# Opening of a two-block kernel: twelve modulation tiles as columns on TensorE, and another order of the first transfers

## Chip, core and metric

The kernel runs on one core of a Trainium2 chip. The metric is the device time of one execution in microseconds. Before the change it is 3318.84 us, the median of 3 runs (3318.71 to 3322.62).

## The reference

The reference computes two blocks, one behind the other, in float32. The first block (two layers of feed-forward, gated convolution, recurrence, pooling, cross attention) turns x into the input of the second one. The second block also has a context branch, which needs nothing of x: it starts from ctx and two condition vectors. This branch opens the kernel, and the change is in its first steps:

```python
mod  = silu(c)     @ ada_w[i] + ada_b[i]      # 6 x 1024 numbers: sh1, sc1, g1, sh2, sc2, g2
modc = silu(c_ctx) @ ada_w[i] + ada_b[i]
hc = rms_norm(xc, norm1_gain[i]) * (1 + csc1) + csh1
qc, kc, vc = project_qkv(hc, w_qkv[i], ...)
```

The modulation of one layer is 48 tiles of 128 numbers for each of the two condition vectors. The first 12 tiles (shift 1 and half of scale 1) and the next 4 (the other half of scale 1) must be there before `hc`.

## The kernel before

Five engines each run a list of their own; they meet in semaphores. SyncE (SP) and GpSimd (POOL) each have a queue of transfers; both feed the same 16 DMA engines. A chunk is a [128, 1024] float32 weight tile of 512 KB. `wring` is a ring of WR = 4 chunks: `load` (L486) waits on `chunk_done` until PE has freed the slot, and `chunk_loads` issues a run of such loads. PE takes a chunk with `chunk(s)`, which waits for `weights_in[s]`.

Opening, layer 0, in the order of each engine:

- SP (L482 to L529): the small table `second`; chunks 0 to 3 into `wring`; chunks 4 to 7 into the upper four places of `rows` (semaphores `early_in`); all of `consts` (ident, mean_d, rot, cos, sin, iota and others; 840 KB); ctx_t (1024 KB); chunks 8 to 11; `first`; `subk`; then 12 QKV chunks and what follows.
- POOL (L678 to L685): c_rows (both condition vectors copied to all partitions, 1024 KB) and the first four of 36 row tiles `ada_rows`, at once. The fifth waits for the end of chunk 7's product and for the landing of chunk 11; from the ninth on each waits for DVE.
- PE (L1397 to L1404): `ada_row_half(h)` forms 512 modulation numbers as rows. The stationary operand is two columns of silu(c) (`cond`), the weight chunk streams through as 512 moving columns, and the result is [2, 512]. ACT copies it to SBUF (`ada_row_take`), and `ada_columns(h)` (L803) turns it into columns with four small matmuls against `ident`. `rms` (L780) is the mean of squares of ctx. The order is: halves 0 and 1, their columns, rms, half 2, its columns, `qkv(0)` (L750 is its matmul).
- ACT (L2074 to L2088): silu of `cond`; silu of `c_rows`; copies of halves 0 and 1; squares of ctx; square root; copy of half 2; `modulate`, which makes `hc`; then the epilogues of `qkv`.
- DVE (L2906 to L2914): `ada_tiles(4)` does four modulation tiles by itself, each as two products with accumulation (L2269) over a row tile; `rms(ctx_t)` (reciprocal L2281 and scaling L2284); waits for `ada_done`; `modulation` (L2249) adds the bias; `gain` (L2256). The other 32 row tiles are done in pieces beside the attention.

Behind the projection follow two rows of layer 1's modulation (L813), the context attention (L1071, L1083, L1092), its output (L737), the expert scores (L1198, L1227), and then the first block. PE waits for `subk` before the scores; `lower_bounds` on DVE (L2868) waits for `first` and `consts`.

Of the kernel before, what the change touches and what calls it, by code (L numbers as in the profile page):

```python
# [22 lines left out]
ACT = mybir.ActivationFunctionType  # L23
AX = mybir.AxisListType.X

P = 128
D = 1024
KT = D // P
# [106 lines left out]
assert sum(MIX_SUMS) + FF_SLOTS == SLOTS  # L135

CONSTS = dict(ident=128, mean_d=128, rot=128, cos=256, sin=256, iota=16, rcount=512, restart=256)
FIRST = dict(ln_g=32, ln_b=32, conv_w=6, lb=4, omlb=4, norm_g=4, pool_scale=2, pool_w=256)
SECOND = dict(ada_b=L * 48, gain1=L * 8, gain2=L * 8, q_gain=L, k_gain=L, sinks=8, c=16)  # L140
# [64 lines left out]
def program(nc, a, out):  # L205

    with ExitStack() as ctx:
        def sems(names):
            return [ctx.enter_context(nc.semaphore(n)) for n in names.split()]
# [25 lines left out]
        (cs_done, cmax_done, cexp_done, cprob_done, cpt_done, cpt_taken, co_done, co_taken) = sems(  # L235
            "cs_done cmax_done cexp_done cprob_done cpt_done cpt_taken co_done co_taken")

        (c_silu, c_rows_in, c_rows_silu, ada_used, ada_taken, ada_done, mods_done, gains_done, early_part_done) = sems(
            "c_silu c_rows_in c_rows_silu ada_used ada_taken ada_done mods_done gains_done early_part_done")
        (sq2_done, ms2_done, std2_done, norm2_done, mod2_done) = sems(  # L240
            "sq2_done ms2_done std2_done norm2_done mod2_done")

# [237 lines left out]
        def _(eng):  # L480
# [7 lines left out]
            def chunk_loads(src, at, n, first=0):  # L488

                turns = n // WR  # L490
                per = {f"weights_{s}": 16 for s in range(WR)}
                if turns > 2:
                    with sp.loop(turns, chunk_done=WR, **per) as i:
                        for s in range(WR):
                            load(s, src[bass.ds(i * WR + (at + s), 1), :, :].rearrange("a p c -> (a p) c"))
                else:
                    for j in range(n):
                        load((first + j) % WR, src[bass.ds(at + j, 1), :, :].rearrange("a p c -> (a p) c"))
# [6 lines left out]
                    a["ffn"][bass.ds(tile, 1), part, :, :].rearrange("a p c -> (a p) c")).then_inc(  # L505
                    ff_in[part][ft % 2], sp.adds(ff_in[part][ft % 2], 16))

            chunk_loads(a["second_w"], 0, WR)
            for s in range(WR):
                eng.dma_start(rows[:, GR - WR + s, :], a["second_w"][WR + s]).then_inc(early_in[s], 16)  # L510
            eng.dma_start(consts[:, 0:n_consts], a["consts"]).then_inc(consts_in, 16)
            eng.dma_start(ctx_t, a["ctx_t"]).then_inc(ctx_in, 16)
            chunk_loads(a["second_w"], 2 * WR, FIRST_ADA - 2 * WR)
            eng.dma_start(first, a["vecs1"]).then_inc(first_in, 16)
            eng.dma_start(subk, a["subk"]).then_inc(subk_in, 16)

            def mod_row_loads(i):
                chunk_loads(a["second_w"], LAYER_1 + WR * ROW_AT[i], WR)

            chunk_loads(a["second_w"], FIRST_ADA, QKV_CHUNKS)  # L520
            mod_row_loads(0)
            mod_row_loads(1)
            chunk_loads(a["second_w"], FIRST_ADA + QKV_CHUNKS, WO_CHUNKS)
# [125 lines left out]
        def _(eng):  # L649
# [25 lines left out]
                                    rows_in[s], po.adds(rows_in[s], 16))  # L675

            eng.dma_start(c_rows, a["c_rows"]).then_inc(c_rows_in, 16)  # L678
            for j in range(ROW_TILES):
                if j == URGENT_TILES:  # L680
# [38 lines left out]
        def _(eng):  # L719
# [3 lines left out]
            def chunk(s):  # L723

                eng.wait_ge(weights_in[s], pe.next(weights_in[s], 16))
                return wring[:, s, :]
# [54 lines left out]
                return ins  # L781

            def ada_row_half(h):

                for s in range(WR):
                    if h == 1:
                        eng.wait_ge(early_in[s], 16)
                        w = rows[:, GR - WR + s, :]
                    else:  # L790
                        w = chunk(s)
                    for k in range(2):
                        ins = mm(ps_b[0:2, h % 2 * 512:(h % 2 + 1) * 512], cond[:, 4 * s + 2 * k:4 * s + 2 * k + 2],
                                 w[:, k * 512:(k + 1) * 512], start=s + k == 0, stop=(s, k) == (WR - 1, 1))
                    if h != 1:
                        ins.then_inc(chunk_done, pe.adds(chunk_done))
                if h == 1:
                    ins.then_inc(early_part_done, pe.adds(early_part_done))

            def ada_columns(h):  # L800
                eng.wait_ge(ada_taken, pe.next(ada_taken))
                for q in range(4):
                    ins = mm(ps_d[:, h * 8 + 2 * q:h * 8 + 2 * q + 2], ada_row[h % 2][0:2, q * P:(q + 1) * P],  # L803
                             ident[0:2, 0:2], start=True, stop=True)
                ins.then_inc(ada_done, pe.adds(ada_done))

            def mod_row_part(bank, s0, s1):

# [585 lines left out]
            eng.sem_inc(up_done, AHEAD["up_done"])  # L1394
            eng.sem_inc(down_done, AHEAD["down_done"])
            eng.wait_ge(c_silu, pe.next(c_silu))
            ada_row_half(0)  # L1397
            ada_row_half(1)
            eng.wait_ge(consts_in, 16)
            ada_columns(0)  # L1400
            ada_columns(1)
            rms()
            ada_row_half(2)
            ada_columns(2)  # L1404
            qkv(0)
            qk_stats(4, 3, False)
            pe.skip(qk_std_done, 1)
# [2 lines left out]
            attention([0, 1], False)  # L1410
            acc_groups(o_t)
            eng.wait_ge(subk_in, 16)
            peer_scores()

# [240 lines left out]
        def _(eng):  # L1656
            ac = Lane(eng)

            def act(out, in_, func, **k):
                return nc.scalar.activation(out, in_, func, **k)  # L1660
# [393 lines left out]
                    at = begin + sum(after[:10])  # L2054
                gelus(at, N_PAIRS)

            def ada_row_take(h):
                if h == 1:
                    eng.wait_ge(early_part_done, ac.next(early_part_done))
                else:  # L2060
                    eng.wait_ge(chunk_done, ac.next(chunk_done, WR))
                act(ada_row[h % 2][0:2, :], ps_b[0:2, h % 2 * 512:(h % 2 + 1) * 512], ACT.Copy).then_inc(
                    ada_taken, ac.adds(ada_taken))

            def peer_gelu():
                eng.wait_ge(dots_done, ac.next(dots_done))
                act(wts[:, :], dots[:, :], ACT.Gelu_apprx_tanh).then_inc(gelu_done, ac.adds(gelu_done))
# [5 lines left out]
            at = sc_["c"][0]  # L2073
            act(cond[:, :], second[:, at:at + 2 * KT], ACT.Silu).then_inc(c_silu, ac.adds(c_silu))  # L2074

            eng.wait_ge(c_rows_in, 16)
            act(c_rows, c_rows, ACT.Silu).then_inc(c_rows_silu, ac.adds(c_rows_silu))

            ada_row_take(0)
            ada_row_take(1)  # L2080
            eng.wait_ge(ctx_in, 16)
            eng.wait_ge(eps_set, ac.next(eps_set))
            squares(ctx_t)
            deviation()
            ada_row_take(2)
            eng.wait_ge(gains_done, ac.next(gains_done))
            modulate(0, 0, 1)
            qkv(0, 0)  # L2088
# [149 lines left out]
        def _(eng):  # L2238
# [39 lines left out]
            def rms(src, cols=ALL):  # L2278
                n = cols.stop - cols.start
                eng.wait_ge(std2_done, ve.next(std2_done))  # L2280
                V.reciprocal(std[:, cols], std[:, cols]).then_inc(dve_step, ve.adds(dve_step))  # L2281
                eng.wait_ge(dve_step, ve.now(dve_step))
                for j in range(4):
                    V.tensor_tensor(h2[:, 2 * j:2 * j + 2, cols], src[:, 2 * j:2 * j + 2, cols],  # L2284
                                                         bcast(std[:, cols].unsqueeze(1), 2, n), ALU.mult).then_inc(
                                                             norm2_done, ve.adds(norm2_done))
# [616 lines left out]

            for t in pool_s:
                V.memset(t, 0.0).then_inc(dve_step, ve.adds(dve_step))
            eng.wait_ge(c_rows_silu, 1)  # L2906
            ada_tiles(URGENT_TILES)
            ve.skip(chunk_done, FIRST_ADA - WR)
            rms(ctx_t)
            eng.wait_ge(ada_done, ve.next(ada_done, FIRST_ADA // WR))  # L2910
            modulation(0, 0, FIRST_ADA, ps_d[:, 0:2 * FIRST_ADA].rearrange("p (j w) -> p j w", w=2))
            modulation(0, FIRST_ADA, 16, ada_cols[:, 0:URGENT_TILES, :])
            gain(0, 0)
# [415 lines left out]
def laid_out(x):  # L3329
# [4 lines left out]
    def fm_chunks(w):  # L3334
        return w.reshape(KT, P, -1, P).transpose(2, 1, 0, 3).reshape(-1, P, D)
# [4 lines left out]
    def ada_chunks(w):  # L3340
        return w.reshape(4, 2, P, -1, 512).transpose(3, 0, 2, 1, 4).reshape(-1, P, D)
# [4 lines left out]
    def act(v):  # L3346
        return v.T.reshape(KT, P, T).transpose(1, 0, 2)

    ffn, mixw, secw = [], [], []
    for l in range(L):  # L3350
        for w in ("ffn1", "ffn2"):
            ffn.append(np.stack([fm_chunks(x[w + "_gate"][l]), fm_chunks(x[w + "_up"][l]),
                                 x[w + "_down"][l].reshape(FT, P, D)], 1))
        cb, cc, ch, rq, rf, ri, rg, pu = np.split(x["w_in"][l], np.cumsum([256, 256, 256, 512, 512, 512, 512]), axis=1)
        ca_v, ca_k = tm_chunks(x["ca_v"][l]), fm_chunks(x["ca_k"][l])
        mixw += [ca_v[:2], fm_chunks(rf), fm_chunks(rq), tm_chunks(ri), fm_chunks(ch), fm_chunks(cc), fm_chunks(cb),
                 fm_chunks(pu), fm_chunks(rg), ca_v[2:6], ca_k[:6], fm_chunks(x["w_out"][l]), ca_k[6:],
                 fm_chunks(x["ca_q"][l]), ca_v[6:], fm_chunks(x["ca_o"][l])]
        if l == 0:
            secw.append(ada_chunks(x["ada_w_2"][0][:, :FIRST_ADA * P]))  # L3360
        else:
            secw.append(ada_chunks(x["ada_w_2"][l]))
        secw += [fm_chunks(x["w_qkv_2"][l][:, 1024:1280]), tm_chunks(x["w_qkv_2"][l][:, 1280:]),
                 (ada_chunks if l else fm_chunks)(x["w_qkv_2"][l][:, :1024]), fm_chunks(x["w_o_2"][l]), fm_chunks(x["peer_w_q_2"][l])]
# [41 lines left out]
```

## Time and profile before

| | value |
|---|---|
| median of 3 runs | 3318.84 us |
| span of the profiled execution | 3334.9 us |
| PE busy | 3099.1 us, 93% |
| DVE busy | 2123.1 us, 64% |
| ACT busy | 952.4 us, 29% |
| POOL busy | 1205.9 us, 36% |
| transfers | 1160.93 MB, mean 348 GB/s |

All of it is one profiled execution on the core that took longest, in us unless ns stands there. A gap on an engine that the chain in (4) does not pass through costs nothing.

```text
span 3334.9 us, 39746 instructions
## 1 busy us (share of the span) xinstructions
PE 3099.1 (93%) x13271; PEld 2203.7 (66%) x13281; DVE 2123.1 (64%) x4271; ACT 952.4 (29%) x2463; POOL 1205.9 (36%) x1129
## 2 busy tenths in 40 slices
PE   8899999999999999999999999977998999987777
PEld 5588888877887888887887755533545765542224
DVE  6677777765556456865555697577565587587544
ACT  2220011121001002221002364334446364443333
POOL 1002544343443442343440044444444044444332
PEclk9999999999999999999999999999999999999999
DMA  8587988788998996788996699999999699999998
GB/s 346 177 296 280 370 349 304 266 329 303 356 352 332 368 348 231 242 324 310 374 355 210 212 420 420 419 419 404 405 421 421 264 418 420 420 419 422 422 421 353
DMA packets 251172, 1160.93 MB, mean 348 GB/s; under 512 B 27160, under 2 KB 34680, under 8 KB 184976
## 3 DMA queue, kind: packets, MB, share of 16 engines
q0 software_dynamic: 152784, 825.30, 61.5%
q1 hardware_dynamic: 98192, 333.71, 27.8%
q8 instruction: 80, 1.31, 0.2%
q14 instruction: 68, 0.56, 0.0%
q10 hardware_dynamic: 48, 0.05, 0.0%
HBM read 1157.85 MB, written 1.10 MB: 348 GB/s over the span
## 4 chain that ended last, share of the span: by engine, by line
PE 66%; DMA 16%; DVE 7%; ACT 4%; issue 2%; POOL 0%; another core or an unknown queue 0%; SPq 0%; ACTq 0%; DVEq 0%; POOLq 0%
PE ps_b L1434 18%; PE ps_a L1369 13%; DMA ring<-in_peer_uv,idx 10%; PE ps_a L1442 9%; PE ps_b L750 6%; PE ps_a L737 5%; DMA arena<-in_peer_uv,idx 4%; ACT arena L1660 3%; DVE ring L2777 2%; PE ps_b L1198 2%; PE ps_b L759 1%; PE ps_b L1139 1%; PE ps_b L1191 1%; DMA ring<-in_ffn 1%; PE ps_a L1191 1%
## 5 line engine op out<-in xcount | busy, mean ns | idle before, releaser
L1369 PE MATMUL ps_a<-ring,arena 128*128 128x512 f32 x1728 | 819.4, 608 | 137.3 <-ACT arena L1660 136.7
L712 POOL DMA_INDIRECT ring<-in_peer_uv,idx x448 | 489.6, 1093 | 908.7 <-PE ps_a L1369 627.4
L2777 DVE SCALAR_TENSOR_TENSOR ring<-ring,h_tm 128x1024 f32<-128x1024 f32 x448 | 546.6, 1222 | 383.5 <-DMA ring<-in_peer_uv,idx 378.1
L672 POOL DMA_INDIRECT ring<-in_peer_uv,idx_now x512 | 569.5, 1112 | 425.5 <-DVE arena L2605 156.9
L1369 PEld LDWEIGHTS ps_a<-ring,arena 128*128 128x128 f32 x1728 | 307.9, 191 | 570.9 <-ACT arena L1660 300.6
L1434 PE MATMUL ps_b<-x_t,ring 128*128 128x256 f32 x2816 | 623.6, 380 | 2.5 <-ACT x_t L1660 0.8
L1434 PEld LDWEIGHTS ps_b<-x_t,ring 128*128 128x128 f32 x2816 | 532.5, 190 | 82.7 <-issue 4.7
L1660 ACT ACTIVATE arena<-ps_b 128x256 f32<-128x256 f32 (+3 forms) x214 | 101.6, 476 | 1271.2 <-PE ps_b L1434 779.4
L1442 PE MATMUL ps_a<-arena,ring 128*128 128x256 f32 x1408 | 318.7, 379 | 0.0
L2605 DVE SCALAR_TENSOR_TENSOR arena<-ring,h_tm 128x1024 f32<-128x1024 f32 x256 | 299.5, 1220 | 25.2 <-DMA ring<-in_peer_uv,idx_now 17.5
L1442 PEld LDWEIGHTS ps_a<-arena,ring 128*128 128x128 f32 x1408 | 267.2, 190 | 39.6 <-issue 3.5
L1660 ACT ACTIVATE wts<-dots 128x1 f32<-128x1 f32 (+1 forms) x514 | 103.6, 202 | 604.9 <-DVE ring L2777 516.6
L2944 DVE SCALAR_TENSOR_TENSOR arena<-ps_b,arena 128x256 f32<-128x256 f32 x88 | 37.3, 424 | 337.9 <-PE ps_b L1434 184.6
L1660 ACT ACTIVATE arena<-consts,wts 128x128 f32<-128x128 f32 x512 | 205.5, 401 | 74.9 <-PE ps_a L1369 29.6
L750 PE MATMUL ps_b<-x_t,wring 128*128 128x256 f32 x896 | 197.8, 381 | 6.6 <-ACT x_t L1660 6.6
L2614 DVE SCALAR_TENSOR_TENSOR arena<-ring,stage,arena 128x1024 f32<-128x1024 f32 x160 | 194.8, 1277 | 1.5 <-DMA ring<-in_peer_uv,idx_now 1.4
L750 PEld LDWEIGHTS ps_b<-x_t,wring 128*128 128x128 f32 x896 | 166.7, 190 | 34.1 <-issue 8.1
L737 PE MATMUL ps_a<-arena,wring 128*128 128x256 f32 (+1 forms) x896 | 175.0, 358 | 6.9 <-issue 3.8
L737 PEld LDWEIGHTS ps_a<-arena,wring 128*128 128x128 f32 x896 | 154.7, 195 | 28.2 <-issue 8.6
L1660 ACT ACTIVATE wts<-wts,gates 128x1 f32<-128x1 f32 x512 | 150.8, 294 | 16.6
L1660 ACT ACT_TABLE_LOAD x109 | 139.8, 1283 | 12.3 <-PE ps_b L1434 8.7
L2614 DVE SCALAR_TENSOR_TENSOR arena<-ring,wts,arena 128x1024 f32<-128x1024 f32 x92 | 115.0, 1287 | 43.8 <-DMA ring<-in_peer_uv,idx_now 43.5
(437 smaller groups left out, 3375.6 us busy)
## 6 DMA issues: line engine op xcount, KB each, us to landing
ring<-in_ffn SPq DMA_DIRECT2D x264, 512.0 KB
wring<-in_second_w SPq DMA_DIRECT2D x172, 512.0 KB
wring<-in_mix_w SPq DMA_DIRECT2D x128, 512.0 KB
ring<-in_ada_rows POOLq DMA_DIRECT2D x36, 512.0 KB, 6.8
ring<-in_second_w SPq DMA_DIRECT2D x12, 1024.0 KB
ring<-in_peer_uv,idx_now POOLq DMA_INDIRECT x512
ring<-in_peer_uv,idx POOLq DMA_INDIRECT x448
arena<-in_second_w SPq DMA_DIRECT2D x13, 512.0 KB, 18.8
```

The costliest lines, as they stand in the source:

```text
L672: G.indirect_dma_start(rows[:, s, :], None, table, bass.IndirectOffsetOnAxis(ap=idx_now[:, half, s:s + 1], axis=0)).then_inc(rows_in[s], p ...
L712: G.indirect_dma_start(pairs[slot].rearrange("p c d -> p (c d)"), None, a["peer_uv"], bass.IndirectOffsetOnAxis(ap=idx[:, b, s:s + 1], axi ...
L737: ins = mm(acc_t[:, j, cols], w[:, k * P:(k + 1) * P], src[:, k, cols], start=k == 0, stop=k == KT - 1)
L750: ins = mm(bank[:, t * T:(t + 1) * T], w[:, k * P:(k + 1) * P], src[:, k, :], start=k == 0, stop=k == KT - 1)
L1191: ins = mm(out, part_of(place, k), src[:, k, :], start=k == 0, stop=k == KT - 1)
L1369: ins = mm(ps_a[:, b * D + j * 512:b * D + (j + 1) * 512], diags[:, at % DIAGS, :], pairs[at % PAIRS][:, 1, j * 512:(j + 1) * 512], start= ...
L1434: ins = mm(bank[:, part * T:(part + 1) * T], fw[:, ft % 2, part, k * P:(k + 1) * P], x_t[:, k, :], start=k == 0, stop=k == KT - 1)
L1442: ins = mm(acc_t[:, j, :], fw[:, ft % 2, 2, j * P:(j + 1) * P], hidden[:, ft % 2, :], start=False, stop=last, skip_group_check=True)
L1660: return nc.scalar.activation(out, in_, func, **k)
L2605: V.scalar_tensor_tensor(acc[s % 2], rows[:, s, :], 1.0, h, ALU.mult, ALU.mult, accum_out=out).then_inc(row_used, ve.adds(row_used))
L2614: ins = V.scalar_tensor_tensor(acc[s % 2], rows[:, s, :], w, acc[s % 2], ALU.mult, ALU.add)
L2777: V.scalar_tensor_tensor(row, row, 1.0, h_tm[:, n // SLOTS, :], ALU.mult, ALU.mult, accum_out=dots[:, n % SLOTS:n % SLOTS + 1]).then_inc(d ...
```

## The change

The twelve tiles are formed as columns. `ada_column(j)` takes chunk j as eight stationary 128x128 weights and moves the two columns of `cond` through each, accumulating over the eight; the result is tile j of ps_d as [128, 2]. The copy on ACT, `ada_columns` and their semaphores go. PE does tiles 0 to 2, then `rms`, then tiles 3 to 11. SP queues two chunks, then ident and mean_d alone (128 KB, `mean_in`), ctx, chunks 2 and 3, chunks 4 to 7, chunks 8 to 11, the 12 QKV chunks, and only then the rest of `consts`, `first` and `subk`. POOL waits for the third chunk before it issues c_rows and row tiles. ACT does the squares and root of ctx ahead of the silu of c_rows, and DVE does `rms` ahead of its first four tiles. PE waits for `consts_in` before the scores.

```diff
+N_EARLY = 2 * P
@@ sync
-            chunk_loads(a["second_w"], 0, WR)
+            chunk_loads(a["second_w"], 0, 2)
+            eng.dma_start(consts[:, 0:N_EARLY], a["consts"][:, 0:N_EARLY]).then_inc(mean_in, 16)
+            eng.dma_start(ctx_t, a["ctx_t"]).then_inc(ctx_in, 16)
+            chunk_loads(a["second_w"], 2, 2, 2)
             for s in range(WR):
                 eng.dma_start(rows[:, GR - WR + s, :], a["second_w"][WR + s]).then_inc(early_in[s], 16)
-            eng.dma_start(consts[:, 0:n_consts], a["consts"]).then_inc(consts_in, 16)
-            eng.dma_start(ctx_t, a["ctx_t"]).then_inc(ctx_in, 16)
             chunk_loads(a["second_w"], 2 * WR, FIRST_ADA - 2 * WR)
+            chunk_loads(a["second_w"], FIRST_ADA, QKV_CHUNKS)
+            eng.dma_start(consts[:, N_EARLY:n_consts], a["consts"][:, N_EARLY:n_consts]).then_inc(consts_in, 16)
             eng.dma_start(first, a["vecs1"]).then_inc(first_in, 16)
             eng.dma_start(subk, a["subk"]).then_inc(subk_in, 16)
-            chunk_loads(a["second_w"], FIRST_ADA, QKV_CHUNKS)
@@ gpsimd
+            eng.wait_ge(weights_in[2], 16)
             eng.dma_start(c_rows, a["c_rows"]).then_inc(c_rows_in, 16)
@@ tensor
+            def ada_column(j):
+                if WR <= j < 2 * WR:
+                    eng.wait_ge(early_in[j - WR], 16)
+                    w = rows[:, GR - 2 * WR + j, :]
+                else:
+                    w = chunk(j % WR)
+                for k in range(KT):
+                    ins = mm(ps_d[:, 2 * j:2 * j + 2], w[:, k * P:(k + 1) * P], cond[:, 2 * k:2 * k + 2], start=k == 0,
+                             stop=k == KT - 1)
+                if j < WR or j >= 2 * WR:
+                    ins.then_inc(chunk_done, pe.adds(chunk_done))
+                elif j == 2 * WR - 1:
                     ins.then_inc(early_part_done, pe.adds(early_part_done))
@@ tensor, main
-            ada_row_half(0)
-            ada_row_half(1)
-            eng.wait_ge(consts_in, 16)
-            ada_columns(0)
-            ada_columns(1)
+            for j in range(3):
+                ada_column(j)
+            eng.wait_ge(mean_in, 16)
             rms()
-            ada_row_half(2)
-            ada_columns(2)
+            for j in range(3, FIRST_ADA):
+                ada_column(j)
             qkv(0)
...
             eng.wait_ge(subk_in, 16)
+            eng.wait_ge(consts_in, 16)
             peer_scores()
@@ scalar
-            eng.wait_ge(c_rows_in, 16)
-            act(c_rows, c_rows, ACT.Silu).then_inc(c_rows_silu, ac.adds(c_rows_silu))
-            ada_row_take(0)
-            ada_row_take(1)
             eng.wait_ge(ctx_in, 16)
             eng.wait_ge(eps_set, ac.next(eps_set))
             squares(ctx_t)
             deviation()
-            ada_row_take(2)
+            eng.wait_ge(c_rows_in, 16)
+            act(c_rows, c_rows, ACT.Silu).then_inc(c_rows_silu, ac.adds(c_rows_silu))
@@ vector
+            eng.wait_ge(ctx_in, 16)
+            rms(ctx_t)
             eng.wait_ge(c_rows_silu, 1)
             ada_tiles(URGENT_TILES)
-            rms(ctx_t)
-            eng.wait_ge(ada_done, ve.next(ada_done, FIRST_ADA // WR))
+            eng.wait_ge(chunk_done, ve.next(chunk_done, FIRST_ADA - WR))
             modulation(0, 0, FIRST_ADA, ps_d[:, 0:2 * FIRST_ADA].rearrange("p (j w) -> p j w", w=2))
```

## Rows read from the trace of the kernel before

**Rows 1.** The page: the span, busy shares, and the chain that ended last.
```profile
span 3334.9 us, 39746 instructions
PE 3099.1 (93%) x13271; PEld 2203.7 (66%) x13281; DVE 2123.1 (64%) x4271; ACT 952.4 (29%) x2463; POOL 1205.9 (36%) x1129
...
PE 66%; DMA 16%; DVE 7%; ACT 4%; issue 2%; POOL 0%; another core or an unknown queue 0%; SPq 0%; ACTq 0%; DVEq 0%; POOLq 0%
```

**Rows 2.** Timeline, 4 to 14 us: start, length, engine, line, count, idle before.
```profile
4.82 3.31 PE L793 MATMUL ps_b<-wring,cond 128*2 128x512 f32 x4 [4.82 <-DMA wring<-in_second_w]
...
8.96 1.88 PE L793 MATMUL ps_b<-wring,cond 128*2 128x512 f32 x4 [0.83 <-DMA wring<-in_second_w]
...
11.47 1.88 PE L793 MATMUL ps_b<-wring,cond 128*2 128x512 f32 x4 [0.63 <-DMA wring<-in_second_w]
```

**Rows 3.** Transfers by queue, first 10 to 19 us, then 19 to 28.
```profile
DMA packets 1041, 3.74 MB, mean 416 GB/s; under 512 B 128, under 2 KB 128, under 8 KB 1041
...
q1 hardware_dynamic: 797, 3.74, 102.1%
```

**Rows 4.** Timeline, 26 to 46 us, the steps that lead to L750.
```profile
26.02 2.19 ACT L1660 ACTIVATE arena<-ctx_t 128x512 f32<-128x512 f32 x4 [0.94 <-DMA ctx_t<-in_ctx_t]
26.70 3.72 PE L780 MATMUL ps_c<-arena,consts 128*128 128x256 f32 x16 [0.37 <-ACT arena L1660]
28.23 1.28 ACT L1660 ACT_TABLE_LOAD   x1
...
30.36 7.03 PE L793 MATMUL ps_b<-wring,cond 128*2 128x512 f32 x16
...
31.67 4.17 POOL L685 DMA_DIRECT2D ring<-in_ada_rows  x8 [27.55 <-DMA wring<-in_second_w]
...
38.06 1.05 PE L803 MATMUL ps_d<-consts,arena 2*128 2x2 f32 x8 [0.68 <-ACT arena L1660]
...
40.39 5.07 PE L750 MATMUL ps_b<-arena,wring 128*128 128x256 f32 x14 [1.28 <-ACT arena L1660]
```

**Rows 5.** One DVE product (timeline), then windows: length, engines' busy, granted clock.
```profile
39.65 1.23 DVE L2269 SCALAR_TENSOR_TENSOR ring<-ring 128x1024 f32<-128x1024 f32 x1
...
38.00:42.00 4.00, 2.66 (x15) 2.08 (x16) 2.75 (x6) 2.36 (x6) 0.00 (x0) 0.98 1.01 411
42.00:45.00 3.00, 3.00 (x8) 2.37 (x9) 2.78 (x7) 1.69 (x4) 0.53 (x1) 0.50 1.04 422
...
120.00:124.00 4.00, 2.14 (x5) 0.84 (x6) 1.87 (x5) 2.23 (x10) 0.53 (x1) 1.00 0.38 131
```

**Rows 6.** Timeline of loads, then groups by shape: page, 0-150, 140.9-144.2 us (mean ns).
```profile
24.39 1.86 PEld L803 LDWEIGHTS ps_d<-consts,arena 2*128 2x128 f32 x16 [0.86 <-DMA consts<-in_consts]
24.39 1.94 PE L803 MATMUL ps_d<-consts,arena 2*128 2x2 f32 x16
...
112.34 0.87 PEld L1083 LDWEIGHTS ps_d<-consts,arena 128*128 128x128 f32 x4
...
118.63 0.47 PEld L1083 LDWEIGHTS ps_d<-consts,arena 128*128 128x128 f32 x4
...
L1434 PEld LDWEIGHTS ps_b<-x_t,ring 128*128 128x128 f32 x2816 | 532.5, 190 | 82.7 <-issue 4.7
...
L793 PEld LDWEIGHTS ps_b<-wring,cond 128*2 128x2 f32 x32 | 2.4, 86 | 19.0 <-issue 13.5 <-DMA wring<-in_second_w 5.5
...
L737 PEld LDWEIGHTS ps_a<-arena,wring 128*128 128x128 f32 x9 | 3.0, 334 | 0.8
```

**Rows 7.** A window of 70 to 80 us, then PE's waits at 98 and 109 us.
```profile
70.00:80.00 10.00, 10.00 (x46) 8.44 (x45) 8.65 (x7) 2.28 (x4) 0.53 (x1) 1.00 0.61 218
...
98.29 5.31 PE L813 MATMUL ps_b<-wring,cond 128*2 128x512 f32 x12 [0.49 <-DMA wring<-in_second_w]
...
109.11 2.80 PE L1071 MATMUL ps_a<-keys_t,arena 128*128 128x256 f32 x8 [3.58 <-ACT arena L1660]
```

**Rows 8.** Timeline at 178 us: the first user of the late tables.
```profile
177.88 0.16 DVE L2868 CAST iota_b<-consts 128x16 bf16<-128x16 f32 x1
```

More of the change, by code:

```diff
@@ L236, in program @@
             "cs_done cmax_done cexp_done cprob_done cpt_done cpt_taken co_done co_taken")
-        (c_silu, c_rows_in, c_rows_silu, ada_used, ada_taken, ada_done, mods_done, gains_done, early_part_done) = sems(
-            "c_silu c_rows_in c_rows_silu ada_used ada_taken ada_done mods_done gains_done early_part_done")
+        (c_silu, c_rows_in, c_rows_silu, ada_used, mean_in, ada_done, mods_done, gains_done, early_part_done) = sems(
+            "c_silu c_rows_in c_rows_silu ada_used mean_in ada_done mods_done gains_done early_part_done")
         (sq2_done, ms2_done, std2_done, norm2_done, mod2_done) = sems(
@@ L506, in ff_loads @@
                     ff_in[part][ft % 2], sp.adds(ff_in[part][ft % 2], 16))
-            chunk_loads(a["second_w"], 0, WR)
+            chunk_loads(a["second_w"], 0, 2)
+            eng.dma_start(consts[:, 0:N_EARLY], a["consts"][:, 0:N_EARLY]).then_inc(mean_in, 16)
+            eng.dma_start(ctx_t, a["ctx_t"]).then_inc(ctx_in, 16)
+            chunk_loads(a["second_w"], 2, 2, 2)
             for s in range(WR):
                 eng.dma_start(rows[:, GR - WR + s, :], a["second_w"][WR + s]).then_inc(early_in[s], 16)
-            eng.dma_start(consts[:, 0:n_consts], a["consts"]).then_inc(consts_in, 16)
-            eng.dma_start(ctx_t, a["ctx_t"]).then_inc(ctx_in, 16)
             chunk_loads(a["second_w"], 2 * WR, FIRST_ADA - 2 * WR)
-            eng.dma_start(first, a["vecs1"]).then_inc(first_in, 16)
-            eng.dma_start(subk, a["subk"]).then_inc(subk_in, 16)
             def mod_row_loads(i):
@@ L520, in _ @@
             chunk_loads(a["second_w"], FIRST_ADA, QKV_CHUNKS)
+            eng.dma_start(consts[:, N_EARLY:n_consts], a["consts"][:, N_EARLY:n_consts]).then_inc(consts_in, 16)
+            eng.dma_start(first, a["vecs1"]).then_inc(first_in, 16)
+            eng.dma_start(subk, a["subk"]).then_inc(subk_in, 16)
             mod_row_loads(0)
@@ L781, in mean_of @@
                 return ins
[L784 to L797, printed above, removed]
-                    ins.then_inc(early_part_done, pe.adds(early_part_done))
[L800 to L805, printed above, removed]
+            def ada_column(j):
[10 more added lines that the diff above has]
+                elif j == 2 * WR - 1:
+                    ins.then_inc(early_part_done, pe.adds(early_part_done))
             def mod_row_part(bank, s0, s1):
@@ L2055, in weighted_sums @@
                 gelus(at, N_PAIRS)
[L2057 to L2063, printed above, removed]
             def peer_gelu():
@@ L2084, in _ @@
             deviation()
-            ada_row_take(2)
+            eng.wait_ge(c_rows_in, 16)
+            act(c_rows, c_rows, ACT.Silu).then_inc(c_rows_silu, ac.adds(c_rows_silu))
+            ac.skip(chunk_done, FIRST_ADA - WR)
+            ac.skip(early_part_done, 1)
             eng.wait_ge(gains_done, ac.next(gains_done))
@@ L2905, in _ @@
                 V.memset(t, 0.0).then_inc(dve_step, ve.adds(dve_step))
+            eng.wait_ge(ctx_in, 16)
+            rms(ctx_t)
             eng.wait_ge(c_rows_silu, 1)
             ada_tiles(URGENT_TILES)
-            ve.skip(chunk_done, FIRST_ADA - WR)
-            rms(ctx_t)
-            eng.wait_ge(ada_done, ve.next(ada_done, FIRST_ADA // WR))
+            eng.wait_ge(chunk_done, ve.next(chunk_done, FIRST_ADA - WR))
             modulation(0, 0, FIRST_ADA, ps_d[:, 0:2 * FIRST_ADA].rearrange("p (j w) -> p j w", w=2))
@@ L3359, in laid_out @@
         if l == 0:
-            secw.append(ada_chunks(x["ada_w_2"][0][:, :FIRST_ADA * P]))
+            secw.append(fm_chunks(x["ada_w_2"][0][:, :FIRST_ADA * P]))
         else:
```

## The prediction

> **What bounds the kernel now.** I read the page first, then the windows, then the timeline of the first 50 us. The profiled span is 3334.9 us, PE is busy for 93% of it [rows 1], and the chain that ended last is 66% PE and 16% DMA [rows 1]. The reader should see that this is one long dependent chain: the opening (the context branch of the second block) comes first and nothing runs ahead of it, so whatever the first projection of that branch gains or loses in start time is carried by everything behind it, unless a resource with work of its own swallows it. The place to price is therefore one number: when the first query/key/value matmul (L750) starts. It starts at 40.39 us [rows 4].
>
> What ends last before it? The timeline shows three phases. From 4.8 us on the product L793 is paced by its weights: 1.88 us of work, released by a DMA, at 8.96 and again at 11.47 us, and so on about every 2.55 us [rows 2]. Two queues share the transfers then; together they move 416 GB/s, and SP's queue alone moves the same 416 GB/s once the other is empty [rows 3]. Then the context tile, queued behind eight chunks and all the constants, lands at 26.02 us, and the mean L780 runs 26.70 to 30.4. Last, PE has four chunks of L793 left (7.03 us from 30.36), though the last chunk landed by 31.67 us, when POOL's wait for it ended. It ends at 37.39; the copy on ACT, the eight small records of L803, three small DVE operations and ACT's first `modulate` lead to 40.39 [rows 4]. So after the data are there, 8.7 us are PE work and hand-overs (40.39 - 31.67). The change goes after these.
>
> **The change part by part, on the transfers.** The transfers needed before L750 are the small table (78 KB), 12 chunks and 4 row tiles of 512 KB, ctx and c_rows of 1024 KB each, and now 128 KB of constants instead of 840: 10446 KB (10.7 MB) instead of 11158 (11.4 MB). At 416 GB/s the difference is 1.75 us, so the last chunk lands at about 29.9 instead of 31.67. Inside that, ctx now follows two chunks: about 1.8 MB are ahead of and in it, some 4.4 us after the first bytes at about 2.5 us: 7 us, where it was 26.02. The third chunk lands at about 8.5 to 9.5, and only then does POOL issue c_rows and four row tiles; from there the queues share as before, and the last row tile lands near 27. DVE needs two products of 1.23 us for each tile, with their gaps about 2.55 us [rows 5], so it is done at about 29.5. None of this is late against 29.9. The rest of the constants, `first` and `subk` (1308 KB, 3.2 us of transfer) go behind twelve QKV chunks. DVE waits for them ahead of L2868 at 177.9 us and PE ahead of the scores, later still [rows 8]; the DMA engines are 61% busy at 70 to 80 us [rows 7], which hides them. Without that cover they would cost up to their 3.2 us. The wait added at the head of POOL holds back only c_rows and the row tiles; ACT's c_rows Silu moves behind the statistics and probably needs two more table loads of 1.28 us [rows 4], both while ACT waits for others. I take all of this at nothing, with 0 to 1 us for the upper end.
>
> **The change part by part, on PE.** Removed: 12 chunks x 4 records of L793 (two matmuls of 512 columns, each recorded twice) and 24 records of L803. Four records are 1.88 us, or 0.43 us each in the steady run of 16 in 7.03 us [rows 4]. Added: for each chunk 8 matmuls with 128x128 stationary weights and 2 moving columns, recorded twice: 16 weight loads and 16 small matmuls. No row has this. The nearest at full clock is L803 itself, 128 columns of weights and 2 moving ones: 16 records in 1.94 us, the loads 1.86, so 0.116 each [rows 6]. That gives 1.86 us a chunk, as good as the 1.72 removed, and then the transfers would pace it all. The other end is the half clock: L1083 loads 128x128 and moves 128 columns in 0.217 us a record there (four loads 0.87 us) against 0.12 at the full one (0.47 for four [rows 6]). The weight load alone carries this: over all full-clock loads of L1434, 128 columns show 190 ns, the 2-column loads of L793 86, a difference of 104; at half clock 128 columns show 334, twice that difference above a short load [rows 6]. So 16 x 0.217 = 3.47 us a chunk, more than the 2.55 in which chunks arrive.
>
> Which clock is granted? The first L793 records show the cost of a start at the lower level: four took 3.31 us, 0.83 each, twice 0.43, and the next group was at full speed [rows 2]. PE's array had then streamed 512 columns per record. The opposite case: between 38 and 42 us PE shows 2.66 us busy, yet the clock drops to 0.50 right after [rows 5], for about 3.4 us. About 1 us of that busy time were the 2-column records of L803. Between 120 and 124 us PE shows less, 2.14 us, in records of 256 and 512 columns, and keeps 1.00 [rows 5]. The other drops of this trace, as the windows view gives them, follow stretches in which PE mostly stood. So small records did not hold the clock. One reservation: L803's weights have 2 rows, the new ones 128. I take the half clock (2.4 becomes 1.2 GHz) as the likelier.
>
> The Trainium skill (TensorE: Matmul & The Clock Gate, What's actually happening) says that the slow clock is the default and activity releases it: a rule against this change, if loads do not count as activity. The same page (LDWEIGHTS) prices a load by its columns alone at columns/1.2 ns, so 107 ns for 128, which would make a chunk 1.7 us; the warm row agrees (116), the row at half clock (217) does not, and the measurement decides.
>
> **The sum.** Chunk 0 is there about 0.6 us earlier than before, as it no longer shares: start 4.2. Three chunks at half clock: 10.4, so 14.6. The mean L780, 16 records of 256 columns, is real streaming: 3.72 us at full clock [rows 4], 7.4 at half, and the clock should come back inside it as it did within L793's first four records; I take 5.4, so 20.0. The full clock then survives for a while: before, it dropped 4.5 us after the last wide record and 2.8 us after the last narrow one. I take 3.2 us, worth 1.7 chunks; 7.3 chunks are left at 3.47, 25.3 us: the tiles are done at 48.5. Then 1.3 us to L750 as before (39.11 to 40.39): 49.8 against 40.39, 9.4 later. The projection starts at half clock instead of dropping into it; before, 3.4 us of it ran so, now 3.4 to 6.8, half of which is lost: 0 to 1.7, taken 0.8. In all **+10.2 us**, a profiled span of 3345.1 and a median of 3318.84 + 10.2 = **3329.0 us**. (The profiled execution is 16 us longer than the median of the runs; I carry the difference over unchanged.) Ends of this case: a mean that gains all its clock at once and a full clock held for 5 us give +6; a mean at 7.4 with no full clock behind it gives 4.2 + 10.4 + 7.4 + 31.2 + 1.3 = 54.5, +14.1, with the projection near +16.
>
> Does later work swallow it? The chain between 40 and 180 us is PE, ACT and DVE hand-overs in order: PE waits for ACT at 109.11 (3.6 us), not for a transfer that would by then be there. The one place in this stretch that is paced by a transfer is 98.29, with 0.5 us [rows 7]. At most 1 us comes back.
>
> **The rivals.**
> *Warm columns.* If 128-row weight loads hold the clock, a chunk is 1.86 us, PE keeps up with the transfers and is one chunk behind the last: 29.9 + 1.9 + 1.3 = 33.1 against 40.39, a gain of 7.3; no drop behind the modulation would add up to 1.7. I take -8: 3310.8 us. For it: 1.86 against 2.55 us of arrival, and the removed copy and turning. Against it: the drop at 42 us. (The Trainium skill's price for a load by its columns, on the page named above, is this case.)
> *Half and half.* The loads count in part and the clock alternates, or the row tiles and DVE end after PE. With half the chunks at each speed after the mean, 20.0 + 4.5 x 1.86 + 4.5 x 3.47 = 44.0, +1.3 for the hand-over is 45.3, +4.9; with the full clock already from the second chunk, near 40, 0. I take +2: 3321.
> *It lies beside other work.* The opening moves but the end doesn't: DVE has 32 row tiles of 2.55 us (82 us) behind the gains. But they start behind the same event as L750, so they shift with it. 0.03 for a time within 2 us of before.
>
> **How the numbers follow.** Half clock 0.66 (3329.0, its own range 3324.5 to 3335), warm columns 0.21 (3310.8), half and half 0.10, hidden 0.03. The likeliest is the prediction. A range over the half clock alone would leave out more than 0.2 with its own tails, so it reaches down to the warm case: 3310 to 3333. A measurement of this kernel can tell about 0.2%, 6.6 us. Slower by more: nearly all of the half-clock case less its lower tail of 0.04, 0.62 and 0.01 of the mixed one: 0.63. Faster by more: warm at -7.3 to -9, of which 0.04 falls short through late row tiles: 0.17. Within: 0.20.
>
> **What would show it.** In the changed profile: ctx_t's squares on ACT near 8 to 10 us; the new PE line with about 192 records; loads 0.217 us apart and a granted clock of 0.50 for most of 22 to 48 us (warm: 0.116, and PE waiting for wring's DMA at each chunk). L780 near 14.6. The first L750 at about 49.8 (warm: 33). From there to the end every stage shifted by the same amount. The prediction is wrong if the clock reads 1.00 through 20 to 35 us, if the narrow records at half clock are not near 0.217, or if the shift of L750 is not found again at the end.

## The result and the profile after

The changed kernel takes 3329.12 us (median of 15 runs, 3324.13 to 3333.91), the kernel before 3320.53 us in the same rounds (15 runs, 3316.68 to 3332.18). The ratio is 1.0021, with a 95% interval of 1.0015 to 1.0028: slower by 7.0 us, 5.0 to 9.3. The plain difference of the two medians is 8.6 us.

Two kernels below are faster than before: the change with wider matmuls (ratio 0.9979) and its order of transfers with the old rows (0.9989, with an interval that ends at 0.9999).

First the timeline of the changed kernel, from the first narrow matmul to the first one of the projection. Columns are start, length, engine, line, operation, count, and the idle time before with its releaser. The narrow matmuls are L796 here, the mean L784, the projection L754.

```profile
5.44 10.37 PE L796 MATMUL ps_d<-cond,wring 128*128 128x2 f32 x48 [5.44 <-DMA wring<-in_second_w]
...
9.74 2.19 ACT L1655 ACTIVATE arena<-ctx_t 128x512 f32<-128x512 f32 x4 [6.88 <-DMA ctx_t<-in_ctx_t]
...
15.67 5.24 PE L784 MATMUL ps_c<-arena,consts 128*128 128x256 f32 x16
...
20.75 1.84 PE L796 MATMUL ps_d<-cond,wring 128*128 128x2 f32 x16
...
22.45 10.91 PE L796 MATMUL ps_d<-cond,ring 128*128 128x2 f32 x64
...
33.23 13.79 PE L796 MATMUL ps_d<-cond,wring 128*128 128x2 f32 x64
...
47.15 0.18 DVE L2234 TENSOR_TENSOR mods<-ps_d,second 128x24 f32<-128x24 f32 x1 [11.15 <-PE ps_d L796]
...
48.40 7.87 PE L754 MATMUL ps_b<-arena,wring 128*128 128x256 f32 x25 [1.38 <-ACT arena L1655]
```

This answers to [rows 4] and [rows 6]. The context tile is squared at 9.74 us instead of 26.02, as the new order intends. But PE, which waits for nothing after 5.44, is itself the bound: 48 records take 10.37 us (0.216 each) ahead of the mean and the last 64 take 13.79 (0.215), while the 16 right behind the mean take 1.84 (0.115). The projection starts at 48.40 us, where it started at 40.39. DVE had been idle for 11.15 us when the tiles came.

The windows of the changed kernel say why: length, busy time of PE, its loads, DVE, ACT and POOL, granted clock, share and GB/s of the transfers.

```profile
20.00:25.00 5.00, 5.00 (x44) 4.90 (x43) 3.44 (x4) 3.67 (x3) 0.00 (x0) 1.00 1.04 411
...
26.00:36.00 10.00, 10.00 (x49) 10.00 (x49) 9.59 (x16) 0.00 (x0) 2.34 (x5) 0.50 0.43 156
```

PE reads as fully busy in both. In the first the clock is 1.00, and the 16 records at 0.115 us confirm it. In the second it is 0.50 (1.2 GHz), with loads of 128x128 weights back to back, and the DMA engines are 43% busy: the transfers were there, and PE was late. Half clock with PE and loads at 100% busy settles the point that the trace before left open: loads of 128 rows do not hold the clock when 2 columns stream behind each.

### The profile page after: what moved, and what is told of

The parts are those of the page before. It is cut to its first block, busy times and chain, and to the rows that moved or that the text cites. A ratio compares the mean times of both kernels' runs of the same rounds, so it can differ in the third digit from the quotient of the medians.

```text
span 3328.7 us, 39987 instructions
## 1 busy us (share of the span) xinstructions
PE 3111.7 (93%) x13391; PEld 2234.0 (67%) x13401; DVE 2123.2 (64%) x4271; ACT 953.6 (29%) x2462; POOL 1214.8 (36%) x1129
## 4 chain that ended last, share of the span: by engine, by line
PE 65%; DMA 17%; DVE 6%; ACT 5%; issue 2%; POOL 0%; SPq 0%; ACTq 0%; DVEq 0%; POOLq 0%
PE ps_b L1429 18%; PE ps_a L1365 12%; DMA ring<-in_peer_uv,idx 12%; PE ps_a L1437 9%; PE ps_b L754 6%; PE ps_a L741 4%; DMA arena<-in_peer_uv,idx 3%; ACT arena L1655 3%; DVE ring L2762 2%; PE ps_b L763 1%; PE ps_b L1194 1%; ACT L1655 1%; PE ps_b L1135 1%; PE ps_b L1187 1%; PE ps_a L1187 1%
## 5 line engine op out<-in xcount | busy, mean ns | idle before, releaser
L675 POOL DMA_INDIRECT ring<-in_peer_uv,idx_now x512 | 579.1, 1131 | 425.7 <-DVE arena L2590 151.8
L754 PE MATMUL ps_b<-x_t,wring 128*128 128x256 f32 x896 | 197.8, 381 | 6.6 <-ACT x_t L1655 6.6
L754 PEld LDWEIGHTS ps_b<-x_t,wring 128*128 128x128 f32 x896 | 166.7, 190 | 34.1 <-issue 8.1
```

The costliest lines, as they stand in the source:

```text
L675: G.indirect_dma_start(rows[:, s, :], None, table, bass.IndirectOffsetOnAxis(ap=idx_now[:, half, s:s + 1], axis=0)).then_inc(rows_in[s], p ...
L754: ins = mm(bank[:, t * T:(t + 1) * T], w[:, k * P:(k + 1) * P], src[:, k, :], start=k == 0, stop=k == KT - 1)
```

## The experiments

The theory: the narrow matmuls leave TensorE at half clock, and this is the whole loss. The rivals: the new order of transfers costs time, or loads of 128 rows are slow in themselves. Each of the four kernels differs from the changed one in the opening alone; the kernel before was timed in the same rounds (3321.27 us, median of 31 runs).

**The new order with the old rows.** The edit takes the narrow matmuls out and keeps every transfer where the change puts it.

```diff
-            for j in range(3):
-                ada_column(j)
+            ada_row_half(0)
             eng.wait_ge(mean_in, 16)
             rms()
-            for j in range(3, FIRST_ADA):
-                ada_column(j)
+            ada_row_half(1)
+            ada_columns(0)
+            ada_columns(1)
+            ada_row_half(2)
+            ada_columns(2)
...
             squares(ctx_t)
+            ada_row_take(0)
             deviation()
```

> The new order of the transfers with the old row form on PE (halves of 512 columns, copy on ACT, turning by small matmuls); the mean of ctx now stands behind the first half. Theory (the new order is sound and the loss of the change is all in the narrow matmuls at half clock): the twelve chunks are paced by their transfers, the last one lands near 30 us, and then 0.9 + 0.7 + 1.1 + 1.3 us lead to the first query/key/value matmul at about 34 us, against 40.39 before and 48.40 in the changed kernel; the end moves by about -6 us (ratio near 0.998). Rival (the new order itself costs time, through the wait at POOL's head or through ctx ahead of the chunks): first query/key/value matmul at 40 us or later, ratio 1.000 or above.

Measured: 3318.23 us against 3321.27, ratio 0.9989 (0.9979 to 0.9999). The timeline of this kernel (L797 is the product, L784 the mean, L754 the projection):

```profile
4.82 9.99 PE L797 MATMUL ps_b<-wring,cond 128*2 128x512 f32 x16 [4.82 <-DMA wring<-in_second_w]
...
14.74 3.72 PE L784 MATMUL ps_c<-arena,consts 128*128 128x256 f32 x16
...
18.39 7.03 PE L797 MATMUL ps_b<-ring,cond 128*2 128x512 f32 x16
...
25.35 1.94 PE L807 MATMUL ps_d<-consts,arena 2*128 2x2 f32 x16
...
27.22 7.03 PE L797 MATMUL ps_b<-wring,cond 128*2 128x512 f32 x16
...
37.35 8.83 PE L754 MATMUL ps_b<-arena,wring 128*128 128x256 f32 x32 [1.38 <-ACT arena L1665]
```

The order costs nothing; it gains 3.0 us at the projection. That is half of what I expected, and the rows show my mistake. I had the twelve chunks paced by their transfers, with one chunk of work behind the last. In fact PE goes from 4.82 to 34.25 us almost without a gap: 9.99, 3.72, 7.03, 1.94 and 7.03 us. Once the mean no longer waits for ctx, PE's own sum is the bound in this form too. Of that sum about 3.0 us are the slow start: the first 16 records take 9.99 us, the later groups of 16 take 7.03.

**The columns with the old order.** The edit puts SP, POOL, ACT and DVE back as they were and keeps `ada_column`.

```diff
-            for j in range(3):
+            for j in range(8):
                 ada_column(j)
-            eng.wait_ge(mean_in, 16)
+            eng.wait_ge(consts_in, 16)
             rms()
-            for j in range(3, FIRST_ADA):
+            for j in range(8, FIRST_ADA):
                 ada_column(j)
```

> The column form on PE with the old order of the transfers: four chunks, four more, all constants, ctx, then four; c_rows and row tiles at once. PE does tiles 0 to 7, the mean, tiles 8 to 11. Theory (half clock, 3.44 us a chunk): eight chunks from about 4.8 us take 27.5 us, to 32.3, the mean 5.2 to 37.6, four chunks 12 to 13.8 us less what a returned clock saves, so about 50, and the first query/key/value matmul at about 51: 10 to 11 us behind the kernel before, ratio 1.003. So the new order should be worth about 2.5 us within the column form. Rival (the new order caused the loss): near 40 us, ratio 1.000.

Measured: 3332.37 us against 3321.27, ratio 1.0031 (1.0020 to 1.0043). Its timeline (L793 the narrow matmuls, L781 the mean, L751 the projection):

```profile
19.12 13.79 PE L793 MATMUL ps_d<-cond,ring 128*128 128x2 f32 x64
...
32.78 6.03 PE L781 MATMUL ps_c<-arena,consts 128*128 128x256 f32 x16
...
38.65 11.57 PE L793 MATMUL ps_d<-cond,wring 128*128 128x2 f32 x64
...
51.50 2.90 PE L751 MATMUL ps_b<-arena,wring 128*128 128x256 f32 x6 [1.28 <-ACT arena L1652]
```

The projection starts 11.1 us later than before, and the loss is there without any of the new order. So the order is worth 3.1 us within the columns (51.50 to 48.40), as it is worth 3.0 within the rows (40.39 to 37.35); the columns cost 11.1 in the old order and 11.05 in the new (37.35 to 48.40). In these profiles the two parts of the change add.

**Columns with 128 moving columns.** The weight loads stay exactly the same; only the width of what streams changes. Of the 128 results, 126 are overwritten by the next tiles or unused.

```diff
-        cond = sb("cond", 2 * KT)
+        cond_wide = sb("cond", P + 2 * KT)
+        cond = cond_wide[:, 0:2 * KT]
...
-                    ins = mm(ps_d[:, 2 * j:2 * j + 2], w[:, k * P:(k + 1) * P], cond[:, 2 * k:2 * k + 2], start=k == 0,
+                    ins = mm(ps_d[:, 2 * j:2 * j + P], w[:, k * P:(k + 1) * P], cond_wide[:, 2 * k:2 * k + P], start=k == 0,
                              stop=k == KT - 1)
...
+            V.memset(cond_wide[:, 2 * KT:], 0.0).then_inc(cond_clear, 1)
```

> The changed kernel with each of the 96 small matmuls moving 128 columns instead of 2: the two condition vectors and 126 columns that are overwritten later. A row of before shows 0.12 us a record for 128x128 weights with 128 moving columns at full clock, about the price of the weight load alone. Theory (the clock, not the load, makes the change slow, and the columns that stream hold it): the granted clock is 1.00 from about 8 us on, records are 0.12 us apart, PE waits for the transfers, and the first query/key/value matmul stands at about 33 us; the end moves by about -7 us against before (ratio 0.998). Rival (loads of 128 rows from a freshly written chunk are slow by themselves, 0.215 us): the same 48 us or more as in the changed kernel, ratio 1.002 or above.

Measured: 3313.31 us against 3321.27, ratio 0.9979 (0.9970 to 0.9987), 7.0 us faster than the kernel before (4.3 to 10.0). Timeline (L798 the tiles, L786 the mean, L756 the projection), then one window:

```profile
5.12 8.06 PE L798 MATMUL ps_d<-cond,wring 128*128 128x128 f32 x48 [5.12 <-DMA wring<-in_second_w]
...
18.25 7.31 PE L798 MATMUL ps_d<-cond,ring 128*128 128x128 f32 x64
25.39 7.53 PE L798 MATMUL ps_d<-cond,wring 128*128 128x128 f32 x64
...
31.37 4.17 POOL L691 DMA_DIRECT2D ring<-in_ada_rows  x8 [17.16 <-DMA wring<-in_second_w]
...
32.69 1.22 DVE L2257 SCALAR_TENSOR_TENSOR ring<-ring 128x1024 f32<-128x1024 f32 x1
...
34.02 0.18 DVE L2237 TENSOR_TENSOR mods<-ps_d,second 128x24 f32<-128x24 f32 x1
...
35.26 7.50 PE L756 MATMUL ps_b<-arena,wring 128*128 128x256 f32 x32 [2.34 <-ACT arena L1658]
...
26.00:36.00 10.00, 7.66 (x65) 7.18 (x63) 7.91 (x17) 1.48 (x3) 4.17 (x8) 1.00 0.95 333
```

Streaming 64 times as many columns makes the tiles faster: 64 records in 7.31 us, 0.114 each, where the narrow ones took 13.79. The window shows the clock at 1.00 where the changed kernel had 0.50. Ahead of the mean it shows as well: 48 narrow records took 10.37 us, all at the slow pace, 48 wide ones 8.06. Only 2 and 128 columns were run, so how few would do is open. This rules out that a load of 128 rows is slow in itself, and it is the decisive run: same loads, same bytes, same order, another clock. The projection starts at 35.26 us, not at 33 as I expected, for two reasons in the rows. PE is the bound again (its tiles end at 25.39 + 7.53 = 32.92, and POOL's wait for the last chunk had ended at 31.37), and the modulation at 34.02 follows DVE's fourth row tile without a gap, so DVE ends last by 1.1 us. The clock also does not drop at the start of the projection, where it did before (the 42 to 45 us window of [rows 5]): the projection's 32 records take 7.50 us, where they took 8.83 in the new order with the old rows.

**The same without POOL's wait.** One line less:

```diff
-            eng.wait_ge(weights_in[2], 16)
             eng.dma_start(c_rows, a["c_rows"]).then_inc(c_rows_in, 16)
```

> The kernel with 128 moving columns, without the wait at POOL's head: c_rows and four row tiles share the transfers from the start, as before the change. The bytes ahead of the first query/key/value matmul are the same. Theory (only the sum of bytes counts): ctx lands about 4 us later (near 13), DVE has its first tiles earlier, the first query/key/value matmul stays within 0.7 us of the kernel with the wait, and so does the time. Rival (the wait is worth its place, since ctx and the mean come late without it): 2 us or more later.

Measured: 3322.15 us against 3321.27, ratio 1.0000 (0.9991 to 1.0009). The whole gain is gone, and my theory that only the sum of bytes counts with it. Timeline (L797 the tiles, L785 the mean, L755 the projection) and one window:

```profile
4.76 3.75 PE L797 MATMUL ps_d<-cond,wring 128*128 128x128 f32 x16 [4.76 <-DMA wring<-in_second_w]
...
9.05 3.78 PE L797 MATMUL ps_d<-cond,wring 128*128 128x128 f32 x16 [0.55 <-DMA wring<-in_second_w]
...
14.41 2.19 ACT L1657 ACTIVATE arena<-ctx_t 128x512 f32<-128x512 f32 x4 [11.48 <-DMA ctx_t<-in_ctx_t]
...
16.99 3.78 PE L797 MATMUL ps_d<-cond,wring 128*128 128x128 f32 x16 [4.16 <-DMA wring<-in_second_w]
20.57 4.82 PE L785 MATMUL ps_c<-arena,consts 128*128 128x256 f32 x16
...
34.15 7.31 PE L797 MATMUL ps_d<-cond,wring 128*128 128x128 f32 x64
...
43.35 8.86 PE L755 MATMUL ps_b<-arena,wring 128*128 128x256 f32 x32 [1.88 <-DMA wring<-in_second_w]
...
16.00:20.00 4.00, 3.01 (x14) 3.01 (x15) 0.00 (x0) 1.88 (x3) 0.00 (x0) 0.52 1.03 411
```

With the queues sharing from the start, ctx is ready at 14.41 instead of 9.82 and the third chunk, queued behind it, at 16.99. PE stands for 0.55 and then for 4.16 us. All three tiles ahead of the mean are slow: 3.75, 3.78 and 3.78 us, 11.3 in all, against 8.06 with the wait. The clock is 0.52 from 16 to 20 us, and the mean takes 4.82 us for 3.62. So the tiles are done at 41.46 us for 32.92, 8.5 later: 4.7 of standing, 3.3 of slower tiles and 1.2 of a slower mean, less 0.6 for an earlier start and rounding. A PE that is the bound afterwards never makes this up, and the projection starts 8.1 us later than with the wait. The wait at POOL's head, which I had taken at nothing, is worth 8 us in the form with 128 columns. With 2 columns it was not tried alone.

## Why the prediction was right, point by point

The mechanism was forecast and found: narrow records at half clock, PE late, the projection late, the end later by about as much. The size came out less well than the time. The projection was to start 9.4 us later and the end to come 10.2 us later; measured are 8.0 at the projection and 7.0 at the end (8.6 by the medians). That 3329.0 us was forecast and 3329.12 measured is luck: the kernel before took 1.7 us more in these rounds (3320.53 for 3318.84), and that happens to fill what the shift fell short of.

The five openings lined up, each by the start of the projection, of the first output product (139.22 us before) and of the same product in the first block (640.48 us before, on the chain of waits), all from the profiles, as shifts against before; the last column is (ratio - 1) x 3321 us from the timed runs:

| kernel | projection | output product | first block | timed |
|---|---|---|---|---|
| changed | +8.0 | +8.3 | +7.5 | +7.0 (5.0 to 9.3) |
| new order, rows | -3.0 | -3.4 | -2.6 | -3.7 (-7.0 to -0.3) |
| columns, old order | +11.1 | +11.6 | +10.0 | +10.3 (6.6 to 14.3) |
| 128 moving columns | -5.1 | -5.5 | -7.8 | -7.0 (-10.0 to -4.3) |
| the same, no wait at POOL | +3.0 | +3.7 | -1.5 | 0.0 (-3.0 to 3.0) |

- *The place.* One number was to be priced, the start of the projection, and the end was to follow it. It does, within the intervals, in all five. What moves on the way is mostly the clock. The output product starts at the lower level in the kernel before, in the changed one and in the new order with the old rows. In the other three it has full clock, and these three are 2.5 us better off behind it. For the 128-column kernel this makes -5.5 into -8.0, so about a third of its gain by the first block is not made in the opening. The last kernel gains another 3 us between 520 and 543 us, 1.7 of them where the kernel before is at 0.50 once more (533.5 to 536.5) and it is not. The output product in the kernel before, and then in the one without the wait at POOL:

```profile
139.00:144.00 5.00, 4.78 (x11) 3.87 (x12) 0.00 (x0) 0.12 (x1) 0.00 (x0) 0.50 0.34 105
...
143.00:148.00 5.00, 5.00 (x24) 4.41 (x25) 0.00 (x0) 0.00 (x0) 0.00 (x0) 1.00 0.32 108
```

- *The clock.* Right, and the main point: 0.50 for most of the narrow stretch. The full clock came back within the mean and lasted through 20 to 25 us.
- *The narrow record.* Taken 0.217 us at half clock from the loads of [rows 6]; measured 0.215 and 0.216. At full clock 0.116 taken, 0.115 measured. The reservation about 2 rows and 128 rows falls: the rows of the weights do not matter for the time, and with 128 rows the clock is not held either.
- *The start.* Mis-sized. Taken 4.2 us because the first chunk shares with nobody; measured 5.44, even later than the 4.82 of [rows 2]. A transfer alone in its queue did not land sooner at the very start: with the new order and the wait PE starts at 4.82 (rows), 5.12 (128 columns) and 5.44 us, and in the three kernels with POOL's transfers beside it at 4.75 to 4.82.
- *The mean.* Taken 5.4 us, measured 5.24.
- *The full clock behind it.* Mis-sized the other way. Taken 3.2 us, worth 1.7 chunks. Measured: 16 records at 0.115, and of the next 64, which took 10.8 us up to 33.2, about 30 must have been quick (30 x 0.115 + 34 x 0.215 = 10.8), so 2.9 chunks. The 1.2 chunks more gain 1.2 x (3.47 - 1.86) = 1.9 us; the late start had cost 0.9 at the end of the mean (20.9 for 20.0). Together 1.0 of the 1.5 us by which the tiles are done sooner (47.02 for 48.5); the rest is the 0.002 us a record and rounding in the hand-overs around the mean.
- *The projection's start at half clock.* It begins at 48.40 instead of 49.8, and the shift grows by 0.3 us to the output product; I had taken 0.8.
- *The transfers.* Right for the change: the last chunk at about 29.9 was never waited for, and the late constants, `first` and `subk` show nowhere. Wrong for what POOL's wait does. "I take all of this at nothing" holds for the changed kernel's own losses, but without the wait the third chunk comes at 17 us.
- *Inside the transfers* two terms were off, and PE hid both. Ahead of and in ctx are 2254 KB (78 of the small table, 1024 of chunks, 128 of constants, 1024 of ctx), 2.3 MB and not 1.8, so 5.5 us and not 4.4. ctx was there at 9.74 for 7, and POOL's wait for the third chunk ended at 11.29 for 8.5 to 9.5. And DVE's four tiles end at 36.0 for 29.5, because DVE takes them behind its `rms`, which waits for the mean (done at 20.9). "None of this is late" holds only because PE is later still: with 128 columns, where PE ends at 32.92, DVE ends last by 1.1 us.
- *The rival of warm columns* was wrong as a forecast and right as a mechanism: with the clock held by wider matmuls it gives -7.0 us, where -8 was worked out, though only -5.1 of the -7.3 at the projection. Its inner sum erred as the first experiment's did: PE is the bound at full clock too, not one chunk behind the transfers.

The Trainium skill (TensorE: Matmul & The Clock Gate, LDWEIGHTS) makes a load cost its columns whatever its rows. The trace agrees at full clock: 0.115 us for 128 rows, 0.116 for 2 rows [rows 6]. Its figure of 107 ns for 128 columns has no clock in it; at half clock the records are 0.215 us apart. The rule on the same page of the Trainium skill that activity releases a slow clock (What's actually happening) agrees with the pair of kernels with 2 and 128 moving columns: 0.50 and 1.00 from 26 to 36 us.

A warning on single executions. The profiled span fell from 3334.9 to 3328.7 us while the timed runs rose by 7. The two chains of waits show where. Before:

```profile
725.07 5.44 PE ps_b L1614 x48
730.51 2.01 issue
732.53 2.05 PE ps_b L1614 x16
734.58 3.10 issue
...
1500.84 3.72 another core or an unknown queue
```

and after, where the same work runs through:

```profile
732.53 7.23 PE ps_b L1609 x64
```

The 7.5 us by which the changed kernel is late at 640 us are gone by 809 us, 5.1 of them in the two gaps shown, and turned by 1500, where some 6 us more follow up to 1525. None of the other five traces has these stalls at those places; their cause is open. Timed runs of one kernel spread over 9 to 16 us here. The loss of 7 us can be read from the opening of one trace, but not from its span.

## What to carry to other kernels

Price a small matmul at both levels of the clock, and look for what streams beside it: weight loads with 2 moving columns let TensorE run at 1.2 GHz even with PE and its loads at 100% busy, and padding the moving operand to 128 columns, which hides under the load, halved their time. When transfers that pace an engine are taken away, sum the engine's own work before you say what is late next. A wait that only holds back a second queue can be worth several microseconds: here 8, with the same bytes.

## What the hardware showed that I had not expected

Wider was faster in absolute time: 64 records with 128 moving columns took 7.31 us, 64 with 2 moving columns 13.79, with the same loads. A busy share of 10.00 of 10.00 us for PE and for its loads went with a granted clock of 0.50. And a second queue let loose 10 us earlier, with the same bytes, moved the start of the projection by 8.1 us: PE stood for 4.7 us of it, and the rest is the lower clock, in all three tiles ahead of the mean (11.3 us for 8.06) and in part of the mean (4.82 for 3.62).
